# Router weights stationary in four column groups, a norm split between VectorE and ScalarE by chunk, and two groups of transposes moved behind the ranks

## The chip, the core and the metric

The program runs on one core of one Trainium2 chip. The metric is the device time of one launch in microseconds (us); lower is better. TensorE (PE) multiplies, VectorE (DVE) and ScalarE (ACT) work on the results, GpSimd (POOL) does side work and issues some DMAs, SyncE (SP) issues the weight loads.

## What is computed

One step of a two-layer decoder for 256 prompt tokens and 32 sample tokens (8 sequences of 4), model width 1024, all in fp32. Every sub-layer is `x += gate * f(RMSNorm(x) * (1 + scale) + shift)`, where shift, scale and gate come from a conditioning vector: one for all prompt tokens, one for each sample sequence. There are four such norms:

- norm 0 feeds a mixer of attention and RWKV-7 heads,
- norm 1 feeds a dense SwiGLU of hidden width 2816,
- norm 2 feeds a mixer that averages over trailing windows of 2, 4, 8 and 16 tokens,
- norm 3 feeds a mixture of 8 experts of hidden width 3584, of which each token takes two:

```
logits = einsum('btd,de->bte', h, router_w) + router_b
top_v, top_i = top_k(logits, 2);  gates = softmax(top_v)
y = sum over e of combine[e] * swiglu(h, wg[e], wu[e], wd[e])
```

## The kernel before

Activations are held transposed: `xT` and `hT` are 128 partitions by 8 chunks (`DC`) of 288 tokens (`N`, 256 prompt then 32 sample). Weights stream through a ring of six 2 MB slots by DMAs that SP issues in order (`load`, later `moe_round`). Every engine runs one hand-written list of instructions in order, and semaphores join the lists; `do(...)` on VectorE also makes the engine wait for its own result before the next instruction, `me.give(...)` doesn't. Eight PSUM banks are handed out in turn by `banks.open`, which waits until the bank's last reader is done.

**A norm.** `mean_square(i)` sums the squares on TensorE. In `mean_of(i)` (L2171) VectorE takes the mean to `rstd`, ScalarE's `root(i)` (L1834) makes the inverse root by Ln and Exp, each with a table load, and VectorE then multiplies all of `xT` by `rstd` in one instruction over 2304 columns (L2175). `modulated(i)` (L2180) scales and shifts the sample columns (L2183, L2184), and then the 256 prompt columns of each chunk in one instruction (L2187, eight of them), whose semaphore `h_ready` lets the consumer take chunk c. TensorE's `hidden(0)` behind norm 1 waits for chunks one by one; behind norm 2 VectorE, POOL and TensorE wait for all eight, and POOL also for `pbuf_copied`, which ScalarE gives after two copies behind `root(2)`.

**Behind norm 2.** VectorE averages the prompt (L2589 to L2600), POOL the samples (L2710 to L2719); then TensorE multiplies by `pool_w` and VectorE adds the result to `xT`, chunk by chunk.

**Behind norm 3.** TensorE computes the logits with `hT` as stationary operand and the router's 8 columns as moving one: three blocks of tokens (128, 128, 32) by eight chunks. It then transposes `hT` to rows in six groups of four transposes (L1781, banks `ht0` to `ht5`; group n holds block n//2), which ScalarE copies to `htok`. VectorE adds the router's bias (L2614), takes the top two and marks them in `pick` (L2623). TensorE waits for `picked`, forms every token's rank in its expert (`rank`), and transposes `xT` to rows in six more groups (`xb0` to `xb5`, L1799), which ScalarE copies too. All twelve copies (`htok_ready` 12) must be done before `moe_gather`, which sorts tokens by expert with one-hot products: part 0 for the first 288 places, part 1 for the next. Meanwhile VectorE turns the ranks into places (`moe_number`), writes the plan of the experts (`moe_plan`), makes the one-hots of part 1 and copies part 0 out of PSUM (L1089); TensorE's part 1 needs those banks. POOL clears padding (L2729) once six groups of `hT` rows are transposed. Then a loop over the experts streams their weights.

The four-group form of a product is there before in `ada`: a stationary operand of 32 columns, chunk c written to PSUM partitions 32*(c%4) onward, the four partial sums copied out and added by a product with the constant `fold`.

Of the kernel before, what the change touches and what calls it, by code (L numbers as in the profile page):

```python
# [10 lines left out]
ALU = mybir.AluOpType  # L11
ACT = mybir.ActivationFunctionType
AX = mybir.AxisListType

P = 128
D = 1024
DC = D // P
NP, NB, NT = 256, 8, 4
NS = NB * NT
N = NP + NS  # L20
BLK = [(0, 128), (128, 128), (256, 32)]
# [9 lines left out]
NE, FE = 8, 3584  # L31
# [151 lines left out]
class Named:  # L183
# [5 lines left out]
    def __call__(self, name):  # L189
        if name not in self.made:  # L190
# [5 lines left out]
ONCE = {  # L196
    "vector": ("vec_copied vec2_copied lf_abs lf_one last_ready rp_mixed kk_scaled rk_ready negF_ready cum_ready "
               "packed k_ready q_ready vs_ready pb_ready pk_ready um_read sas_ready ys_ready gn_centred "
               "mix_ready exts_zero ext_done picked top_ready placed planned numbered weighted y2 y0 y1"),
    "scalar": ("siluc c_copied lf_exp lf_ln wl_tanh gl_sigmoid kk_squared kk_rooted qk_squared qk_rooted "  # L200
               "so_copied fst_copied gn_squared gn_rooted gate_spread top_exped scaled2 scaled0 scaled1"),
    "tensor": ("c_turned vec_turned vec2_turned lf_turned last_turned um_mm so_mm fst_mm route_mm rank_mm"),
    "gpsimd": ("vrow_zero silucT_zero last_zero lf_spread hats s0t_scaled tables_zero pad_zero"),
}


# [36 lines left out]
def spread(ap, axis, n):  # L243

    ap = ap.unsqueeze(axis)
    shape = list(ap.shape)
    shape[axis] = n
    return ap.to_broadcast(shape)
# [30 lines left out]
def build_program(nc, a, y_p, y_s, k_p, k_s, v_p, v_s, lf_p, lf_s, st_p, st_s, sh_p, sh_s, pool_p, pool_s):  # L279

    ctx = ExitStack()
    with ctx:
        def sb(name, shape, dt=F32):
            return ctx.enter_context(nc.sbuf_tensor(name, shape, dt))

        s = Named(nc, ctx)
        once = Once(s)
# [9 lines left out]
        banks = Banks([ctx.enter_context(nc.psum_tensor(f"bank{i}", [P, 512], F32)) for i in range(8)])  # L297
# [4 lines left out]
        def K(name, rows=P):  # L302
            at, n = CONST[name]
            return const[0:rows, at:at + n]
# [3 lines left out]
        xT, hT, tmpT, yT = (wide[:, DC * N * i:DC * N * (i + 1)].rearrange("p (c t) -> p c t", c=DC) for i in range(4))  # L308
        modT = [sb(f"modT{i}", [P, 48, 9]) for i in range(2)]
        gainT = [sb(f"gainT{i}", [P, DC, 9]) for i in range(4)]  # L310
        silucT = sb("silucT", [P, DC, 32])
        vT = sb("vT", [P, 3, P])
        rstd = sb("rstd", [P, N])
        low = sb("low", [P, 3 * HW])
        w2, a2, g2 = (low[0:r, HW * i:HW * (i + 1)] for i, r in enumerate((LORA, LORA, GLORA)))
        fbias = sb("fbias", [H, 1])
        routerw = sb("routerw", [P, DC, NE])
        routerb = sb("routerb", [P, NE])
        pages = sb("pages", [1, NB * NPG], I32)
        ring = sb("ring", [P, SLOTS * SLOT])  # L320
# [134 lines left out]
            return t.rearrange("p n (c a) k -> p n c a k", a=2)[:, :, :, a, :]  # L455

        small = sb("small", [P, 64])

        NPLAN = ITEMS + 1
        plan = ring[0:1, 4 * SLOT + 3 * DC * P:4 * SLOT + 3 * DC * P + 4 * NPLAN + 8].bitcast(I32)  # L460
# [38 lines left out]
        logit = R.cut(3, NE)  # L499
# [7 lines left out]
        placed = R.cut(3, 2, NE)  # L507
# [23 lines left out]
        seat, upper, shift = R.cut(NE), R.cut(NE), R.cut(NE)  # L531
# [588 lines left out]
        def _(pe):  # L1120
            def mm(out, lhsT, rhs, start, stop):
                return pe.matmul(out, lhsT, rhs, start=start, stop=stop, skip_group_check=True)  # L1122
# [4 lines left out]
            b = banks.open(pe, "c", once("c_copied"))  # L1127
            for c in range(DC):
                last = pe.transpose(b[:, 9 * c:9 * c + 9], scrow[0:9, P * c:P * (c + 1)], ident[0:9, 0:9])
# [3 lines left out]
            for n, (blk, c0, nc_) in enumerate(XJOBS):  # L1133
                w = BLK[blk][1]
                b = banks.open(pe, f"x{n}", (s("x_copied"), n + 1))
# [43 lines left out]
            b = banks.open(pe, "vec", once("vec_copied"))  # L1179
# [25 lines left out]
            n = 0  # L1205
# [561 lines left out]
            mean_square(3)  # L1767


            b = banks.open(pe, "route", (s("logits"), 3))  # L1770
            for blk, (t0, w) in enumerate(BLK):
                for c in range(DC):
                    if blk == 0:
                        pe.wait_ge(s("h_ready"), 3 * DC + c + 1)
                    last = mm(b[0:w, NE * blk:NE * (blk + 1)], hT[:, c, t0:t0 + w], routerw[:, c, :], c == 0, c == DC - 1)
            last.then_inc(once.give("route_mm"), 1)
            for n in range(6):
                t0, w = BLK[n // 2]
                b = banks.open(pe, f"ht{n}", (s("htok_ready"), n + 1))
                for c in range(4):  # L1780
                    last = pe.transpose(b[0:w, P * c:P * (c + 1)], hT[:, 4 * (n % 2) + c, t0:t0 + w], ident)  # L1781
                last.then_inc(s("ht_mm"), 1)

            pe.wait_ge(*once("picked"))
            b = banks.open(pe, "rank", once("placed"))
# [5 lines left out]
            for e in range(3):  # L1791
                we = BLK[e][1]
                last = mm(b[0:P, 3 * NE:4 * NE], K("ones")[0:we, 0:P], pick[0:we, e, :], e == 0, e == 2)
            last.then_inc(once.give("rank_mm"), 1)
            for n in range(6):
                t0, w = BLK[n // 2]
                b = banks.open(pe, f"xb{n}", (s("htok_ready"), n + 7))
                for c in range(4):
                    last = pe.transpose(b[0:w, P * c:P * (c + 1)], xT[:, 4 * (n % 2) + c, t0:t0 + w], ident)  # L1799
                last.then_inc(s("ht_mm"), 1)  # L1800
# [4 lines left out]
        def _(act):  # L1805
# [23 lines left out]
            def inverse_root(v, sem):  # L1829

                me.step(act.activation(v, v, ACT.Ln), chain)
                me.give(act.activation(v, v, ACT.Exp, scale=-0.5), sem)

            def root(i):  # L1834
                act.wait_ge(s("ms_read"), i + 1)
                inverse_root(rstd[:, :], s("rooted"))

            square_all(0)
            root(0)
# [244 lines left out]
            act.wait_ge(s("mix_stored"), 16 * CACHE_STORES)  # L2084
            square_all(1)
            root(1)
            for n in range(FF // P):
                act.wait_ge(s("gate_mm"), n + 1)
                if n >= 2:
                    act.wait_ge(s("act_ready"), n - 1)  # L2090
                me.give(act.activation(ffsilu[:, n % 2, :], banks[f"gate{n}"][:, 0:N], ACT.Silu), s("silu_ready"))  # L2091
                if n >= 4 and (n % 4 == 3 or n == FF // P - 1):
                    ada(1, 2 * (n // 4) - 2)
                    ada(1, 2 * (n // 4) - 1)
            ada(1, 10)
            ada(1, 11)
            square_all(2)
            root(2)
            for half in range(2):
                act.wait_ge(s("pb_mm"), half + 1)  # L2100
                act.wait_ge(*once("exts_zero"))
                me.give(act.activation(exts[:, 4 * half:4 * half + 4, :, 1:16],
                                       banks[f"pb{half}"][:, 0:480].rearrange("p (c b r) -> p c b r", c=4, r=PBUF),
                                       ACT.Copy), s("pbuf_copied"))
# [9 lines left out]
                copy(dst[0:w, 512 * (n % 2):512 * (n % 2 + 1)], banks[f"gr{n}"][0:w, :], s("hl_copied"))  # L2114
            square_all(3)
            root(3)
            act.wait_ge(*once("ext_done"))
            for n in range(6):
                w = BLK[n // 2][1]
# [19 lines left out]
        def _(dve):  # L2139
# [4 lines left out]
            def do(ins, sem=None):  # L2144
                me.step(ins, sem or chain)
# [15 lines left out]
            def mod(i, part):  # L2161

                at = 24 * (i % 2) + 8 * part
                return modT[i // 2][:, at:at + 8, :]
# [6 lines left out]
            def mean_of(i):  # L2171
                dve.wait_ge(s("ms_ready"), i + 1)
                do(TS(rstd[:, :], banks[f"ms{i}"][:, 0:N], 1.0 / D, RMS_EPS, ALU.mult, ALU.add), s("ms_read"))
                dve.wait_ge(s("rooted"), i + 1)
                do(TT(hT[:, :, :], xT[:, :, :], spread(rstd[:, :], 1, DC), ALU.mult))  # L2175

            def by_seq(ap):
                return ap.rearrange("p c (b t) -> p c b t", t=NT)
# [1 line left out]
            def modulated(i):  # L2180

                hs = by_seq(hT[:, :, NP:N])
                do(TT(hs, hs, spread(gainT[i][:, :, 1:9], 3, NT), ALU.mult))  # L2183
                do(TT(hs, hs, spread(mod(i, 0)[:, :, 1:9], 3, NT), ALU.add))  # L2184
                for c in range(DC):
                    v = hT[:, c, 0:NP]
                    me.give(TS(v, v, gainT[i][:, c, 0:1], mod(i, 0)[:, c, 0:1], ALU.mult, ALU.add), s("h_ready"))  # L2187

            def residual(src, gate_, j):
# [420 lines left out]


            dve.wait_ge(*once("route_mm"))
            for blk, (_, w) in enumerate(BLK):
                me.give(TT(logit[0:w, blk, :], banks["route"][0:w, NE * blk:NE * (blk + 1)], routerb[0:w, :], ALU.add), s("logits"))  # L2614
            dve.wait_ge(s("logits"), 3)
            for blk, (_, w) in enumerate(BLK):
                do(dve.max(top[0:w, blk, :], logit[0:w, blk, :]))
# [18 lines left out]
        def _(pool):  # L2636
            me = Counted(pool)
            me.step(pool.memset(vrow[:, 1:3, :], 0.0), once.give("vrow_zero"))
            me.step(pool.memset(silucT[:, :, :], 0.0), once.give("silucT_zero"))
            for dst, src in vector_rows()[1]:  # L2640
                pool.dma_start(dst, src).then_inc(s("vec2_loaded"), 16)

# [99 lines left out]
        def _(sp):  # L2742
# [13 lines left out]
            for g in range(4):  # L2756
                load(g)
            small_loads = [(w2[:, :], a["rwkv_w2"][0]), (a2[:, :], a["rwkv_a2"][0]), (g2[:, :], a["rwkv_g2"][0]),
                           (fbias[:, :], a["fox_f_bias"].rearrange("o h -> h o")),
                           (routerw[:, :, :], a["moe_router_w"][0].rearrange("(c p) e -> p c e", p=P)),  # L2760
                           (routerb[:, :], a["moe_router_b"].to_broadcast([P, NE])),
                           (pages[:, :], a["page_table"].rearrange("b j -> (b j)").unsqueeze(0))]
            for dst, src in small_loads:
                sp.dma_start(dst, src).then_inc(s("small_loaded"), 16)
            for g in range(4, MIX_TILE):
# [97 lines left out]
```

## Time and profile before

| | |
|---|---|
| median of 3 runs | 1833.42 us (1832.2 to 1835.81) |
| the profiled execution | 1833.56 us, span 1831.7 us |
| TensorE busy | 1671.6 us, 91% of the span |
| VectorE, ScalarE, POOL busy | 362.6, 230.2, 90.2 us |
| mean granted TensorE clock | 0.955 of full |
| HBM read | 472.13 MB, 262 GB/s over the span |

The time of an execution is its span on the core and some 2 us around it. Busy times are of the whole program and say little of a single stage; the stages of this change lie at 388 to 395 us (norm 1), 691 to 717 us (norm 2 and the pooling) and 725 to 781 us (norm 3, router, gather). A granted clock of 1.00 is 2.4 GHz, 0.50 is 1.2 GHz. A product in fp32 appears as two matmul records, a transpose as one.

### The profile page before, as it was taken

What the parts mean: (1) busy time and instruction counts of PE and PEld (TensorE: products, weight loads), DVE (VectorE), ACT (ScalarE), POOL (GpSimd) and SP (SyncE); (2) the same over time, 40 slices, a digit from 0 to 9 for tenths busy, and PEclk for the clock granted to TensorE, in tenths of its full rate; (3) what the DMA queues carried; (4) which work ended last, traced back from release to release, by engine and by line L of the source; (5) the groups of instructions that cost most, each with busy time, mean ns of one, the idle gap of its engine ahead of it and who ended that gap; (6) DMA issues with size and microseconds to landing.
All of it is one profiled execution on the core that took longest, in us unless ns stands there. A gap on an engine that the chain in (4) does not pass through costs nothing.

```text
span 1831.7 us, 28188 instructions
## 1 busy us (share of the span) xinstructions
PE 1671.6 (91%) x11184; PEld 1228.8 (67%) x11185; DVE 362.6 (20%) x779; ACT 230.2 (13%) x458; POOL 90.2 (5%) x142
## 2 busy tenths in 40 slices
PE   5999799889999995977999999999999999999873
PEld 3677676667777774732678798698779678877321
DVE  2225754520111138510000000100001000001002
ACT  2014333210000013200100000100000100000001
POOL 4000420100000004000000000000000000000001
PEclk8999899899999998788999999999999999999987
DMA  9762234732665553059979879899999999999994
GB/s 337 255 238 92 85 97 95 268 125 94 227 230 207 193 194 142 1 210 389 392 242 336 317 286 332 300 348 357 349 342 367 345 317 350 377 348 340 393 387 179
DMA packets 234963, 480.19 MB, mean 262 GB/s; under 512 B 16320, under 2 KB 90436, under 8 KB 234756
## 3 DMA queue, kind: packets, MB, share of 16 engines
q1 hardware_dynamic: 229259, 470.47, 71.7%
q0 software_dynamic: 4080, 5.44, 1.0%
q10 hardware_dynamic: 1552, 3.28, 0.5%
q8 instruction: 52, 0.85, 0.2%
q14 instruction: 20, 0.16, 0.0%
HBM read 472.13 MB, written 7.38 MB: 262 GB/s over the span
## 4 chain that ended last, share of the span: by engine, by line
PE 81%; DMA 7%; DVE 5%; SPq 3%; issue 2%; ACT 1%; ACTq 0%; DVEq 0%
PE bank L1122 79%; DMA ring<-in_moe_w_up 5%; DMA ring<-in_ada_w 1%; SPq L2772 1%; SPq L2779 1%; SPq L2754 1%; DVE wide L2175 0%; DVE wide L2596 0%; DMA ring<-in_state_rwkv 0%; PE bank L728 0%; DVE ring L2458 0%; PE bank L1781 0%; ACT other L761 0%; PE bank L1308 0%; SPq L2803 0%
## 5 line engine op out<-in xcount | busy, mean ns | idle before, releaser
L1122 PE MATMUL bank<-wide,ring 128*128 128x144 f32 (+4 forms) x4560 | 686.7, 317 | 16.5 <-DVE wide L2187 9.3
L1122 PEld LDWEIGHTS bank<-wide,ring 128*128 128x128 f32 (+2 forms) x4560 | 608.1, 183 | 100.0 <-issue 33.9
L1122 PE MATMUL bank<-ring 128*64 128x512 f32 (+4 forms) x1824 | 294.2, 477 | 40.4 <-DMA ring<-in_moe_w_up 26.8
L1122 PE MATMUL bank<-other,ring 128*128 128x144 f32 (+3 forms) x1760 | 269.4, 321 | 0.0
L1122 PEld LDWEIGHTS bank<-other,ring 128*128 128x128 f32 (+1 forms) x1760 | 245.5, 187 | 24.1 <-issue 5.0
L1122 PEld LDWEIGHTS bank<-ring 128*64 128x64 f32 (+2 forms) x1824 | 118.8, 147 | 196.2 <-issue 188.3
L1122 PE MATMUL bank<-ring,other 128*64 128x512 f32 x560 | 128.0, 596 | 8.4 <-ACT other L761 8.4
L834 DVE TENSOR_TENSOR other<-other,bank 64x512 f32<-64x512 f32 (+1 forms) x40 | 24.5, 613 | 442.0 <-ACT other L758 442.0
L1122 PEld LDWEIGHTS bank<-ring,other 128*64 128x64 f32 x560 | 38.4, 137 | 75.4 <-issue 64.3
L852 DVE TENSOR_TENSOR other<-other,bank 128x288 f32<-128x288 f32 (+3 forms) x48 | 20.9, 436 | 339.2 <-PE bank L1122 313.0
L1122 PEld LDWEIGHTS bank<-const,other 64*128 64x128 f32 (+3 forms) x624 | 54.4, 165 | 34.3 <-issue 27.8
L758 ACT ACTIVATE other<-bank 64x512 f32<-64x512 f32 (+1 forms) x40 | 21.6, 540 | 394.5 <-PE bank L1122 382.6
L771 ACT ACTIVATE other<-bank 128x288 f32<-128x288 f32 (+3 forms) x48 | 18.9, 396 | 350.1 <-PE bank L1122 331.5
L1122 PE MATMUL bank<-const,other 64*128 64x64 f32 (+4 forms) x624 | 61.4, 262 | 1.0 <-DVE other L834 0.7
L1810 ACT ACTIVATE other<-bank 128x512 f32<-128x512 f32 (+6 forms) x71 | 35.6, 527 | 180.4 <-PE bank L1122 147.4
L1122 PE MATMUL bank<-ring,silucT 128*32 128x512 f32 x384 | 50.0, 653 | 5.9 <-DMA ring<-in_ada_w 5.9
L2733 POOL TENSOR_TENSOR small<-const 128x1 f32<-128x1 f32 x1 | 0.2, 193 | 1061.8 <-DMA expert_rows<-ring 1061.8
L2553 DVE TENSOR_TENSOR other<-other,bank 128x288 f32<-128x288 f32 x22 | 10.0, 454 | 163.7 <-PE bank L1122 163.7
L2091 ACT ACTIVATE other<-bank 128x288 f32<-128x288 f32 x22 | 9.0, 410 | 217.4 <-PE bank L1122 217.4
L1122 PE MATMUL bank<-other 128*128 128x288 f32 (+3 forms) x128 | 33.2, 437 | 2.9 <-DVE other L977 1.8
L761 ACT ACTIVATE other<-bank 128x256 f32<-128x256 f32 (+1 forms) x40 | 14.3, 357 | 157.1 <-PE bank L1122 157.1
L1122 PEld LDWEIGHTS bank<-other 128*128 128x128 f32 (+2 forms) x128 | 22.2, 205 | 12.5 <-issue 3.2
(361 smaller groups left out, 859.8 us busy)
## 6 DMA issues: line engine op xcount, KB each, us to landing
ring<-in_moe_w_gate SPq DMA_DIRECT2D x32, 2048.0 KB, 8.2
ring<-in_moe_w_up SPq DMA_DIRECT2D x32, 2048.0 KB, 12.8
ring<-in_moe_w_down SPq DMA_DIRECT2D x32, 2048.0 KB, 16.7
ring<-in_ada_w SPq DMA_DIRECT2D x24, 2048.0 KB, 11.4
ring<-in_moe_w_gate SPq DMA_DIRECT2D x32, 1536.0 KB, 11.2
ring<-in_moe_w_up SPq DMA_DIRECT2D x32, 1536.0 KB, 14.9
ring<-in_moe_w_down SPq DMA_DIRECT2D x32, 1536.0 KB, 16.5
ring<-in_w_in SPq DMA_DIRECT2D x5, 2048.0 KB, 9.2
```

What stands on the lines that cost most here:

```text
L758: act.activation(sg[0:HALF, part, 0:P * n], B[part][HALF:P, 0:P * n], ACT.Silu).then_inc(s("moe_silu"), 2)
L761: act.activation(eaT_few[:, j0:j0 + n, :], B[TURN + part][:, 0:n * HALF].rearrange("p (j q) -> p j q", j=n), ACT.Copy).then_inc(s("moe_sil ...
L771: act.activation(sg[:, p % 2, 0:w], B[2 * (p % 2)][:, 0:w], ACT.Silu).then_inc(s("moe_silu"), 3 if p == 3 else 1)
L834: dve.tensor_tensor(ea[0:HALF, part, 0:P * n], sg[0:HALF, part, 0:P * n], B[part][0:HALF, 0:P * n], ALU.mult)\
L852: dve.tensor_tensor(eaT[:, 2 * p:2 * p + n, 0:k], sg[:, p % 2, 0:n * k].rearrange("p (c q) -> p c q", c=n), B[2 * (p % 2) + 1][:, 0:n * k] ...
L1122: return pe.matmul(out, lhsT, rhs, start=start, stop=stop, skip_group_check=True)
L1810: me.give(act.activation(out, in_, ACT.Copy), sem)
L2091: me.give(act.activation(ffsilu[:, n % 2, :], banks[f"gate{n}"][:, 0:N], ACT.Silu), s("silu_ready"))
L2553: do(TT(ffact[:, i % 2, n % 4, :], ffsilu[:, n % 2, :], banks[f"up{n}"][:, 0:N], ALU.mult), s("act_ready"))
L2754: sp.dma_start(dst, src).then_inc(s(f"slot{place_of(g)}"), 16)
L2772: return sp.value_load(pages[0:1, NPG * q + j:NPG * q + j + 1], min_val=0, max_val=a["cache_fox_k"].shape[1] - 1)
L2779: sp.dma_start(dst, src).then_inc(s(sem), 16)
```

## The change

- Norms 1 to 3: no instruction over all of `hT`. While ScalarE makes the root, VectorE multiplies the samples by their gain; after it, the samples by `rstd`, and adds their shift. For each chunk, VectorE multiplies the prompt columns by gain and `rstd` in one instruction with two tensor inputs and ScalarE's `shifted(i)` adds the shift as a bias and gives `h_ready`. Norm 0 stays.
- Router: `routerw` is padded with zeros to 32 columns (a POOL memset at the start, for which SP waits before the small loads). Eight products, one for each chunk as it comes, with 32 stationary columns and all 288 tokens moving, into four column groups; VectorE copies the bank to `router_part`, and three products with `fold` give the logits. Group 0 of the `hT` transposes stands ahead of the wait for that copy, groups 1 to 3 behind the logits, groups 4 and 5 behind the ranks.

```
+    b = banks.open(pe, "route", once("part_copied"))
+    for c in range(DC):
+        pe.wait_ge(s("h_ready"), 3 * DC + c + 1)
+        last = mm(b[32 * (c % 4):32 * (c % 4) + 32, 0:N], routerw[:, c, :], hT[:, c, :], c < 4, c >= 4)
     last.then_inc(once.give("route_mm"), 1)
...
+    rows_of_h(0)
+    pe.wait_ge(*once("part_copied"))
+    b = banks.open(pe, "logit", (s("logits"), 3))
+    for blk, (t0, w) in enumerate(BLK):
+        last = mm(b[0:w, NE * blk:NE * (blk + 1)], router_part[:, t0:t0 + w], K("fold")[:, 0:NE], True, True)
+    last.then_inc(once.give("logit_mm"), 1)
+    for n in range(1, 4):
+        rows_of_h(n)
     pe.wait_ge(*once("picked"))
...
     last.then_inc(once.give("rank_mm"), 1)
+    rows_of_h(4)
+    rows_of_h(5)
...
+    def shifted(i):
+        shift = modT[i // 2][:, 24 * (i % 2):24 * (i % 2) + 8, :]
+        for c in range(DC):
+            act.wait_ge(s("h_scaled"), DC * (i - 1) + c + 1)
+            v = hT[:, c, 0:NP]
+            me.give(act.activation(v, v, ACT.Identity, bias=shift[:, c, 0:1]), s("h_ready"))
...
     def mean_of(i):
...
+        if i:
+            hs = by_seq(hT[:, :, NP:N])
+            do(TT(hs, by_seq(xT[:, :, NP:N]), spread(gainT[i][:, :, 1:9], 3, NT), ALU.mult))
         dve.wait_ge(s("rooted"), i + 1)
-        do(TT(hT[:, :, :], xT[:, :, :], spread(rstd[:, :], 1, DC), ALU.mult))
+        if i == 0:
+            do(TT(hT[:, :, :], xT[:, :, :], spread(rstd[:, :], 1, DC), ALU.mult))
...
     def modulated(i):
...
+        if i:
+            do(TT(hT[:, :, NP:N], hT[:, :, NP:N], spread(rstd[:, NP:N], 1, DC), ALU.mult))
+        else:
+            do(TT(hs, hs, spread(gainT[i][:, :, 1:9], 3, NT), ALU.mult))
         do(TT(hs, hs, spread(mod(i, 0)[:, :, 1:9], 3, NT), ALU.add))
         for c in range(DC):
             v = hT[:, c, 0:NP]
+            if i:
+                me.give(STT(v, xT[:, c, 0:NP], gainT[i][:, c, 0:1], rstd[:, 0:NP], ALU.mult, ALU.mult), s("h_scaled"))
+                continue
             me.give(TS(v, v, gainT[i][:, c, 0:1], mod(i, 0)[:, c, 0:1], ALU.mult, ALU.add), s("h_ready"))
...
     dve.wait_ge(*once("route_mm"))
+    do(dve.tensor_copy(router_part, banks["route"][:, 0:N]), once.give("part_copied"))
+    dve.wait_ge(*once("logit_mm"))
```

`root(1)`, `root(2)` and `root(3)` on ScalarE are each followed by `shifted` of the same norm.

## Rows read from the trace of the kernel before

**Rows 1.** the page: span, and bytes moved per second in 40 slices
```profile
span 1831.7 us, 28188 instructions
...
GB/s 337 255 238 92 85 97 95 268 125 94 227 230 207 193 194 142 1 210 389 392 242 336 317 286 332 300 348 357 349 342 367 345 317 350 377 348 340 393 387 179
```

**Rows 2.** the chain of waits in order of time (start us, us, what)
```profile
391.10 2.57 DVE wide L2175
...
395.18 295.86 PE bank L1122 x1360
...
732.69 7.92 PE bank L1122 x48
...
745.44 1.81 PE bank L1122 x18
...
766.84 0.47 DVE wide L1089
```

**Rows 3.** timeline of norm 1 (start us, us, engine, line; in brackets idle before)
```profile
394.62 2.68 DVE L2187 TENSOR_SCALAR wide<-wide,gainT,modT 128x256 f32<-128x256 f32 x8
...
395.18 7.02 PE L1122 MATMUL bank<-wide,ring 128*128 128x288 f32 x18 [6.97 <-DVE wide L2187]
```

**Rows 4.** groups by form, VectorE, then ScalarE (busy us, mean ns | idle)
```profile
L2187 DVE TENSOR_SCALAR wide<-wide,gainT,modT 128x256 f32<-128x256 f32 x32 | 10.7, 406 | 0.1
...
L2191 DVE SCALAR_TENSOR_TENSOR wide<-wide,modT 128x256 f32<-128x256 f32 x8 | 3.9, 485 | 0.3
...
L1089 DVE COPY wide<-bank 128x288 f32<-128x288 f32 x8 | 3.4, 453 | 8.2 <-PE bank L1122 8.1
...
L1919 ACT ACTIVATE ring<-ring,small 128x256 f32<-128x256 f32 x8 | 3.6, 500 | 10.3 <-DVE small L2393 10.3
```

**Rows 5.** windows: busy of PE, PEld, DVE, ACT, POOL; PEclk, DMA share, GB/s
```profile
393.00:394.00 1.00, 0.00 (x0) 0.00 (x0) 0.96 (x2) 0.00 (x0) 0.00 (x0) 0.62 0.00 0
395.10:398.00 2.90, 2.82 (x6) 2.14 (x7) 2.19 (x7) 0.00 (x0) 0.00 (x0) 0.50 0.00 0
400.00:402.00 2.00, 2.00 (x9) 1.52 (x8) 0.00 (x0) 0.25 (x1) 0.00 (x0) 0.98 0.00 0
743.00:745.20 2.20, 2.20 (x14) 1.87 (x13) 0.39 (x3) 1.50 (x4) 0.00 (x0) 0.59 0.00 0
770.00:774.00 4.00, 4.00 (x14) 3.01 (x13) 1.58 (x9) 0.72 (x2) 0.00 (x0) 0.74 0.00 0
795.00:800.00 5.00, 5.00 (x28) 2.02 (x26) 0.68 (x1) 0.59 (x1) 0.00 (x0) 1.00 0.18 25
```

**Rows 6.** timeline of norm 2's pooling stage
```profile
700.49 1.23 DVE L2589 COPY other<-wide 128x2048 f32<-128x2048 f32 x1
...
700.58 1.39 POOL L2710 COPY other<-wide 128x256 f32<-128x256 f32 x1 [347.24 <-DVE wide L2187]
...
702.06 4.25 POOL L2714 TENSOR_TENSOR other<-other 128x1216 f32<-128x1216 f32 x1
...
704.28 2.58 DVE L2596 SCALAR_TENSOR_TENSOR wide<-wide 128x512 f32<-128x512 f32 x1
```

**Rows 7.** timeline from the router to the gather
```profile
740.54 4.90 PE L1781 MATMUL bank<-const,wide 128*128 128x128 f32 x24
740.72 0.30 DVE L2614 TENSOR_TENSOR low<-bank,routerb 128x8 f32<-128x8 f32 x3 [5.92 <-PE bank L1122]
...
743.08 0.18 DVE L2623 TENSOR_TENSOR low<-low 128x24 f32<-128x24 f32 x1
...
745.57 1.27 POOL L2729 MEMSET wide<- 128x1408 f32 x1 [23.35 <-PE bank L1781]
...
747.93 2.98 ACT L1810 ACTIVATE other<-bank 128x512 f32<-128x512 f32 x6 [1.82 <-PE bank L1799]
...
751.01 13.13 PE L1122 MATMUL bank<-other 128*128 128x288 f32 x48 [1.00 <-DVE other L977]
```

**Rows 8.** timeline of TensorE, one four-group product at the low clock
```profile
35.97 3.64 PE L1122 MATMUL bank<-ring,silucT 128*32 128x512 f32 x16 [3.33 <-DMA ring<-in_ada_w]
```

More of the change, by code:

```diff
@@ L198 @@
                "packed k_ready q_ready vs_ready pb_ready pk_ready um_read sas_ready ys_ready gn_centred "
-               "mix_ready exts_zero ext_done picked top_ready placed planned numbered weighted y2 y0 y1"),
+               "mix_ready exts_zero ext_done part_copied picked top_ready placed planned numbered weighted y2 y0 y1"),
     "scalar": ("siluc c_copied lf_exp lf_ln wl_tanh gl_sigmoid kk_squared kk_rooted qk_squared qk_rooted "
                "so_copied fst_copied gn_squared gn_rooted gate_spread top_exped scaled2 scaled0 scaled1"),
-    "tensor": ("c_turned vec_turned vec2_turned lf_turned last_turned um_mm so_mm fst_mm route_mm rank_mm"),
-    "gpsimd": ("vrow_zero silucT_zero last_zero lf_spread hats s0t_scaled tables_zero pad_zero"),
+    "tensor": ("c_turned vec_turned vec2_turned lf_turned last_turned um_mm so_mm fst_mm route_mm logit_mm rank_mm"),
+    "gpsimd": ("vrow_zero silucT_zero routerw_zero last_zero lf_spread hats s0t_scaled tables_zero pad_zero"),
 }
@@ L316, in build_program @@
         fbias = sb("fbias", [H, 1])
-        routerw = sb("routerw", [P, DC, NE])
+        routerw = sb("routerw", [P, DC, 32])
         routerb = sb("routerb", [P, NE])
@@ L457, in build_program @@
         small = sb("small", [P, 64])
+        router_part = tmpT[:, 0, :]
         NPLAN = ITEMS + 1
@@ L1767, in _, with rows_of_h @@
             mean_square(3)
[L1770 to L1775, printed above, removed]
+            b = banks.open(pe, "route", once("part_copied"))
+            for c in range(DC):
+                pe.wait_ge(s("h_ready"), 3 * DC + c + 1)
+                last = mm(b[32 * (c % 4):32 * (c % 4) + 32, 0:N], routerw[:, c, :], hT[:, c, :], c < 4, c >= 4)
             last.then_inc(once.give("route_mm"), 1)
-            for n in range(6):
+            def rows_of_h(n):
                 t0, w = BLK[n // 2]
@@ L2086, in _ @@
             root(1)
+            shifted(1)
             for n in range(FF // P):
@@ L2098, in _ @@
             root(2)
+            shifted(2)
             for half in range(2):
@@ L2116, in _ @@
             root(3)
+            shifted(3)
             act.wait_ge(*once("ext_done"))
@@ L2182, in modulated @@
                 hs = by_seq(hT[:, :, NP:N])
-                do(TT(hs, hs, spread(gainT[i][:, :, 1:9], 3, NT), ALU.mult))
+                if i:
+                    do(TT(hT[:, :, NP:N], hT[:, :, NP:N], spread(rstd[:, NP:N], 1, DC), ALU.mult))
+                else:
+                    do(TT(hs, hs, spread(gainT[i][:, :, 1:9], 3, NT), ALU.mult))
                 do(TT(hs, hs, spread(mod(i, 0)[:, :, 1:9], 3, NT), ALU.add))
@@ L2612, in _ @@
             dve.wait_ge(*once("route_mm"))
+            do(dve.tensor_copy(router_part, banks["route"][:, 0:N]), once.give("part_copied"))
+            dve.wait_ge(*once("logit_mm"))
             for blk, (_, w) in enumerate(BLK):
-                me.give(TT(logit[0:w, blk, :], banks["route"][0:w, NE * blk:NE * (blk + 1)], routerb[0:w, :], ALU.add), s("logits"))
+                me.give(TT(logit[0:w, blk, :], banks["logit"][0:w, NE * blk:NE * (blk + 1)], routerb[0:w, :], ALU.add), s("logits"))
             dve.wait_ge(s("logits"), 3)
@@ L2639, in _ @@
             me.step(pool.memset(silucT[:, :, :], 0.0), once.give("silucT_zero"))
+            me.step(pool.memset(routerw[:, :, :], 0.0), once.give("routerw_zero"))
             for dst, src in vector_rows()[1]:
@@ L2759, in _ @@
                            (fbias[:, :], a["fox_f_bias"].rearrange("o h -> h o")),
-                           (routerw[:, :, :], a["moe_router_w"][0].rearrange("(c p) e -> p c e", p=P)),
+                           (routerw[:, :, 0:NE], a["moe_router_w"][0].rearrange("(c p) e -> p c e", p=P)),
                            (routerb[:, :], a["moe_router_b"].to_broadcast([P, NE])),
                            (pages[:, :], a["page_table"].rearrange("b j -> (b j)").unsqueeze(0))]
+            sp.wait_ge(*once("routerw_zero"))
             for dst, src in small_loads:
```

## The prediction

> **What bounds the kernel now.** I read the page first, then the chain of waits in order of time, then the timeline of the stretches that the change touches, and last the windows with the granted clock. The profiled execution took 1833.56 us, span 1831.7 [rows 1]; that is 0.14 above the median of three runs and within their spread, so I sum against it and correct nothing. A change of over 0.2% (3.7 us) is about what can be told from none.
>
> The chain is TensorE nearly throughout: 295.86 us in one piece behind norm 1 [rows 2]. Three pieces are not: the norms, where TensorE waits for VectorE, and the way from the router to the gather, a chain TensorE - VectorE - TensorE - VectorE. There the memory is quiet: slice 17 of 40 moves 1 GB/s [rows 1], since the first round's weights have landed and nothing more can load until TensorE frees a slot; at 795 to 800 us the DMA share is only 0.18 [rows 5]. So a microsecond gained before 795 brings the whole expert loop forward, its weight stream included. I expect no part of the gain to be lost there.
>
> **Norm 1.** T is the moment at which VectorE goes on after the root, 391.10. Before, T is followed by 2.57 [rows 2], two small instructions until 394.62, 0.46 each, and eight chunks; TensorE resumes at 395.18, T + 4.08 [rows 3]. After, one small instruction has moved into VectorE's wait for the root, two remain (0.92), then the first product with two tensor inputs: 0.485 by the row of that form from SBUF [rows 4], then ScalarE with a per-partition operand on 256 columns, 0.50 [rows 4], and about 0.04 and 0.15 for the two hand-overs: T + 2.1. Gain **2.0** (1.6 to 2.2). A table load for Identity, were one needed, would run in the 1.4 us in which ScalarE waits for the first chunk, so I charge none unless it lasts longer; Silu's load behind the shifts has TensorE's first group of products over it.
>
> Pace: VectorE's eight single-input chunks took 2.68 though one lasts 0.406 [rows 3, 4], so back to back they overlap by 0.08; I give the new form 0.405 per chunk (0.33 to 0.485). ScalarE keeps up with that. TensorE needs about twice 0.47 per chunk at the low clock [rows 5], so only the first chunk counts.
>
> The clock: it fell at 393.2 (0.62 on average from 393 to 394), 5.0 us after TensorE's last record (395.18 - 6.97 [rows 3]), and came back at 400.0 [rows 5]: 4.8 us of products at 1.2 GHz, worth 2.4. After the change TensorE resumes at 393.2, just at the fall, five microseconds into the gap as before. It may keep the clock (2.4) or not (0). I take the middle, **1.2**.
>
> **Norm 2.** Here everybody waits for the last chunk: before at T + 6.20 (394.62 + 2.68 in norm 1 [rows 3]), after at 0.92 + 0.485 + 7 x 0.405 + 0.54 = T + 4.78. Gain 1.4, less a hand-over of 0.07. But the next stage is two engines taking turns: VectorE's L2596 started at 704.28 and took 2.58, ending 0.55 after POOL's L2714 (702.06 + 4.25 = 706.31) [rows 6], and so it goes in all four levels. POOL starts behind two ScalarE copies that now stand behind the shifts, so POOL starts no earlier than before. It still is ready before VectorE's first long addition ends, which is what POOL's own L2714 seems to wait out, so the pair should move as a whole: **1.35**. If POOL's start decides, 0; if the pace is 0.33, 1.9.
>
> **Norm 3 and router.** In norm 3, T = 728.6: 732.69 [rows 2] less the 4.08 of norm 1. The last chunk is ready at T + 4.78 = 733.4; TensorE has taken the others as they came, and ends two records later. The row for a four-group product: 16 records of 512 columns in 3.64 at the low clock [rows 8], 0.23 each, so four overlap. The last pair is in one group and can't overlap: about 0.5 each for 288 columns, 734.7 with both hand-overs. Copy of the bank 0.453 [rows 4], 735.3. Group 0 of the transposes fits under it (4 of 0.20). The three products with fold are six records; the nearest row is the router's own, 48 in 7.92 [rows 2], 0.165 each: 1.0, so the bias starts at 736.55 instead of 740.72 [rows 7]. If the groups didn't overlap, 16 records of 0.64 would end at 741 and this gain would be gone.
>
> From the bias to `picked` is 743.08 + 0.18 - 740.72 = 2.54 [rows 7]: 739.1. Before, this was not the limit: 24 transposes at 0.20 (4.90 [rows 7]) held the ranks until 745.44 [rows 2]. Now twelve stand in this stretch, done at 738.9. Ranks start at 739.25, 6.2 earlier. They took 1.81 at the high clock [rows 2]; at the low one 18 x 0.165 = 2.97. Gain at their end (747.25 before) 5.05 or 6.2; I take **5.6**.
>
> **Ranks to gather.** What is late next? VectorE: it needs 766.84 - 747.25 = 19.6 us from the ranks to the copy of part 0 [rows 2], unchanged instructions. TensorE must have finished part 0 by then. Before, it started 3.8 behind the ranks, when ScalarE's six copies ended (747.93 + 2.98), and took 13.13 [rows 7]: 16.9. Now eight copies of 0.5 and 32 transposes stand there: start at 4.9 with the high clock, 6.5 if the clock rises only during the transposes; end at 18.0 to 19.6. Just covered: cost **0**. If that cover goes, each later microsecond is paid in full.
>
> POOL's memset of 1.27 waits for six transposed groups [rows 7]. It ran while VectorE was idle; now it starts about 0.9 behind the ranks, under VectorE's placing. If VectorE is held by it as by L2714, the rest of it (0.9) is paid; if not, nothing. I take **-0.5**. The Trainium skill ("SBUF — State Buffer", "Who interferes with whom") says that a VectorE instruction with two SBUF inputs contends with a GpSimd instruction that reads SBUF, not with one that only writes; rows 6 show a reading one, which agrees, and none here shows a memset. By it the sum would be up to 0.5 better.
>
> Costed at nothing: the new memset of `routerw` (POOL at 1.4 us; SP reaches its wait some 17 us later), POOL's row loads behind it (0.3 later by the rate of the 1.27 us memset [rows 7], and not used for tens of us), the two bank openings (their readers are long done).
>
> **Sum.** 2.0 + 1.2 + 1.35 + 5.6 - 0.5 = 9.65; 1833.56 - 9.65 = 1823.9, forecast **1824.0**. Best case 2.2 + 2.4 + 1.9 + 6.2 = 12.7, 1820.9; with a little scatter 1820.3. Small case: no clock gain, no gain in norm 2, 5.05 for the ranks, 0.9 for the memset, 2.4 of uncovered gather: 1.6 + 5.05 - 0.9 - 2.4 = 3.35, 1830.2.
>
> **Rivals.**
>
> *A, late gather.* The clock stays low past the transposes. Products of 128 rows then brought it back after 4.8 us in norm 1, and from the end of the first copy, 767.3 [rows 2], to 771.9 (0.74 from 770 to 774 [rows 5]). Transposes end 6.5 + 0.9 behind the ranks, the gather takes 13.13 + 2.4, end 22.9 against 19.6: 3.3 lost. With the ranks at 5.05: 2.0 + 0 + 1.35 + 5.05 - 0.5 - 3.3 = 4.6, **1829.0**. For it: the fold products and ranks are small, and the router's small products before didn't raise the clock in their 7.9 us [rows 2]. Against it: before, the clock rose at 744.8 (0.59 from 743 to 745.2 [rows 5]), when TensorE had done nothing but transposes for 4.3 us. The skill ("TensorE: Matmul & The Clock Gate", "Part 4: PE-mode transpose") says that the full clock doesn't engage for transposes; that would make A the outcome. The trace disagrees in that row, and the measurement decides. Chance 0.16.
>
> *B, no gain.* The earlier start is given back in the expert loop because its weights limit it. For it: 300 to 390 GB/s there [rows 1]. Against it: the stream is idle before 795 and starts when TensorE frees a slot. About 1833.5. Chance 0.05.
>
> *C, slower.* The clock stays low through the whole gather. Decided at the end of part 0: 48 records of 0.47 (6 in 2.82 [rows 5]) are 22.6, end 7.4 + 22.6 = 30 against 19.6, 10.4 lost; part 1, of as many records, would take 22.6 too, against 13.13 and 2.4: 7.1 more. 2.0 + 1.35 + 5.05 - 0.5 - 17.5 = -9.6: **1843.2**. Both rises above speak against it. Chance 0.03.
>
> *D, no overlap* of the column groups (the change would not do what it says): the router ends at 741, ranks near 745.3 at the low clock, 1.0 late at their end: 2.0 + 1.35 - 1.0 - 0.5 - A's 3.3 = -1.45, **1835.0**. Rows 8 are against it. Chance 0.03.
>
> The forecast's own group has 0.73 and all of it is faster by over 0.2%; A lies with most of its weight there too (0.15). Faster 0.87, with 0.01 taken off for scatter; within 0.2% 0.09 (B, D and a little of A); slower 0.04 (C and that scatter). The range 1820.3 to 1830.5 holds the forecast's group and A and leaves out B, C, D and the tails, some 0.15.
>
> **What would show it.** Right: L2175 only once in the program; TensorE resumes 2.1 us after VectorE in norm 1; the copy L2589 starts 4.85 after the root's end in norm 2; the bias 8 us behind norm 3's T (12.1 before); VectorE's L1089 19.6 to 20.5 behind the ranks. Wrong: a table load between root and first shift on the path, TensorE's part 0 ending behind VectorE's one-hots (A), or the expert loop longer than 1 us more than before (B).

## The result and the profile after

The changed kernel takes 1857.51 us (median, 1854.72 to 1858.48); the kernel before, timed beside it, 1832.81. Ratio 1.0131, 95% interval 1.0113 to 1.0148: **slower by 24.7 us**. I had forecast 1824.0 and a range up to 1830.5, with 0.04 for slower.

Here is the chain of waits of the changed kernel, in order of time (start us, us, what), at the places of [rows 2, 3, 6] and on into the expert loop.

```profile
390.24 0.45 ACT rstd L1843
...
392.88 294.99 PE bank L1123 x1360
...
695.87 1.24 DVE other L2621
...
726.09 3.87 PE bank L1123 x16
...
734.06 2.08 PE bank L1123 x18
...
756.12 0.47 DVE wide L1090
...
770.51 8.25 issue
778.76 8.57 PE bank L1123 x32
...
1181.60 1.50 issue
...
1437.32 11.91 issue
...
1514.73 5.30 issue
...
1713.22 12.07 issue
```

Up to 778.76 everything came as worked out. The ranks start at 734.06 where they started at 745.44 [rows 2], the copy at the gather is at 756.12 instead of 766.84, and the first product of the expert loop is 10.4 us earlier than in the kernel before, whose chain has at these places:

```profile
789.16 19.37 PE bank L1122 x94
...
1188.10 1.41 issue
...
1442.05 1.45 issue
...
1697.71 1.42 issue
```

The gaps at 1181.60, 1437.32 and 1713.22 (before: 1188.10, 1442.05, 1697.71) stand where TensorE goes back to the loop's head, ahead of its third, fourth and fifth expert. The second, third and fourth are the heavy ones, with many tokens; the gap at 1514.73 lies between the first two rounds of the fourth.

The loss is in the expert loop, which neither the change nor my sum touched: from its first product to the end of the span 1042.54 us before and 1077.84 after. The windows of these two stretches, before and then after (length; busy us and count of PE, PEld, DVE, ACT, POOL; granted clock, DMA share, GB/s):

```profile
789.16:1831.70 1042.54, 962.76 (x6200) 705.14 (x6200) 81.60 (x141) 71.83 (x153) 5.80 (x7) 0.97 0.92 334
```
```profile
778.76:1856.60 1077.84, 972.93 (x6200) 714.50 (x6200) 81.60 (x141) 71.93 (x153) 5.80 (x7) 0.95 0.89 323
```

The work is the same, 6200 products and the same counts on every engine. TensorE stands still 25.1 us longer (104.9 for 79.8) and is busy 10.2 us longer, at a mean granted clock of 0.95 for 0.97. What it waits for in the loop (us in total, times, longest), before and then after:

```profile
PE bank L1122 <- DMA ring<-in_moe_w_up: 26.8, 6, 5.8
PE bank L1122 <- issue: 20.7, 6, 7.9
```
```profile
PE bank L1123 <- issue: 48.6, 7, 12.8
PE bank L1123 <- DMA ring<-in_moe_w_up: 25.2, 7, 5.7
```

The waits for weights are no longer than before. The whole difference stands under "issue": nothing that the profile follows released TensorE. The window from 1437.3 to 1449.2 (columns as above) shows the DMA engines full and the granted clock falling in the gap, and the next row that it is still coming back afterwards; products behind such a gap run slower for a while, and TensorE is busy longer.

```profile
1437.30:1449.20 11.90, 0.00 (x0) 0.00 (x0) 0.01 (x1) 0.00 (x0) 0.00 (x0) 0.63 1.04 398
1449.20:1461.00 11.80, 11.77 (x76) 11.78 (x77) 0.45 (x1) 0.41 (x1) 0.00 (x0) 0.79 0.24 99
```

A queue that I had not read answers what TensorE waited for. These are two lines of the pages (engines' busy us and instruction counts; DMA queue: packets, MB, share), first before, then after, and last the queues of the changed kernel in the window 1434 to 1452 alone:

```profile
PE 1671.6 (91%) x11184; PEld 1228.8 (67%) x11185; DVE 362.6 (20%) x779; ACT 230.2 (13%) x458; POOL 90.2 (5%) x142
...
q8 instruction: 52, 0.85, 0.2%
```
```profile
PE 1676.7 (90%) x11158; PEld 1231.4 (66%) x11159; DVE 358.9 (19%) x780; ACT 239.9 (13%) x482; POOL 89.5 (5%) x143
...
q8 instruction: 64, 1.05, 0.2%
```
```profile
q1 hardware_dynamic: 2619, 6.18, 90.8%
q10 hardware_dynamic: 331, 0.85, 11.9%
q8 instruction: 2, 0.03, 0.7%
```

q8 carries instructions, 16,384 B to a packet. The kernel before has 52 such packets, the last at 1236.9 us; the changed one has 64, with twelve at 1438.6 and later. TensorE's own sequencer, read from the trace's records, stands still around the two packets of that window:

```
                start us   ns
branch (L932)    1434.90  6331   the loop's way back to its head; packet at 1438.6
5 instructions   1441.29  ...    the head's first five
(nothing)        1442.1 to 1446.85   packet at 1444.4
4 instructions   1446.85  ...    the rest of the head
```

So a border between two fetched blocks lay behind the fifth of the nine instructions that open each expert, and both halves had to be fetched again. The program explains the border: a product is four instructions (two weight loads and two multiplies, as the counts show: 26 fewer of each for 13 fewer products). The change takes 13 products, 52 instructions, out of TensorE's code ahead of the loop and adds one wait, so the loop's code begins 51 instructions earlier. The Trainium skill ("Advanced Engine Details and Errata", "ISA Cache") says that TensorE's instruction memory has 128 KB in lines of 16 KB, 256 instructions each; the packets agree with the line. In those units the loop, 1715 instructions by the program, begins at 251 after, five ahead of the border, and began 51 further on before, at 46 of the next block.

### The profile page after: what moved, and what is told of

Its sections match the earlier page's. It is cut to its first block, busy times and chain, and to the rows that moved or that the text cites. A ratio compares the mean times of both kernels' runs of the same rounds, so it can differ in the third digit from the quotient of the medians.

```text
span 1856.6 us, 28164 instructions
## 1 busy us (share of the span) xinstructions
PE 1676.7 (90%) x11158; PEld 1231.4 (66%) x11159; DVE 358.9 (19%) x780; ACT 239.9 (13%) x482; POOL 89.5 (5%) x143
## 4 chain that ended last, share of the span: by engine, by line
PE 80%; DMA 7%; DVE 5%; issue 4%; SPq 3%; ACT 1%; ACTq 0%; DVEq 0%
PE bank L1123 79%; DMA ring<-in_moe_w_up 5%; DMA ring<-in_ada_w 1%; SPq L2808 1%; SPq L2815 1%; SPq L2789 0%; DVE wide L2628 0%; PE bank L729 0%; SPq L2839 0%; ACT L1843 0%; DVE ring L2490 0%; ACT other L762 0%; PE bank L1309 0%; DMA ring<-in_state_rwkv 0%; ACT wide L1855 0%
## 5 line engine op out<-in xcount | busy, mean ns | idle before, releaser
L1123 PEld LDWEIGHTS bank<-wide,ring 128*128 128x128 f32 (+2 forms) x4560 | 615.2, 185 | 114.3 <-issue 48.8
L1123 PE MATMUL bank<-ring 128*64 128x512 f32 (+4 forms) x1824 | 296.8, 480 | 49.9 <-DMA ring<-in_moe_w_up 25.2
L1821 ACT ACTIVATE other<-bank 128x512 f32<-128x512 f32 (+6 forms) x71 | 35.3, 527 | 164.2 <-PE bank L1123 147.7
L1123 PE MATMUL bank<-wide,const 128*128 128x288 f32 (+1 forms) x82 | 28.0, 486 | 4.0 <-ACT wide L1838 2.1
```

Of the source, the lines that this page charges most:

```text
L1821: me.give(act.activation(out, in_, ACT.Copy), sem)
```

## The experiments

**Theory 1**: the loss is instruction fetches, caused by where the loop's code lies. **Theory 2**: the earlier start meets the weight stream in another phase. **Theory 3**: the longer code of the other engines, or another order of experts. The first four runs move TensorE's code alone, by waits on a semaphore that was passed long ago (two calls make one instruction; e1's page counts 28215 instructions for the changed kernel's 28164, 51 more):

```diff
+            for n in range(51):           # e1; 8 in e2, 4 in e3; 205 in the kernel before for e4
+                pe.wait_ge(s("h_ready"), 3 * DC + 1)
+                pe.wait_ge(s("h_ready"), 3 * DC + 1)
             moe_tensor(pe, mm)
```

> The changed kernel with 51 waits on long-satisfied semaphores (102 calls, two to an instruction) put into TensorE's code just ahead of the gather, where TensorE stands idle for over 10 us. They do nothing but push the expert loop's code back to where the kernel before had it against the 256-instruction (16 KB) blocks in which instructions are fetched. Theory 1 (the lost 35 us are TensorE's instruction fetches: the shorter router code moved the loop onto a block border): about 1822.5 us (1820 to 1826), the TensorE gaps at the three heavy experts back at about 1.5 us, 52 packets on the instruction queue. Theory 2 (the loop starts 10.4 us earlier and meets the weight transfers in another phase): 1857. Theory 3 (the longer instruction streams of ScalarE and VectorE, or another order of the experts): 1857.

Measured: **1821.92 us**, ratio to before 0.9944 (0.9927 to 0.9961). The gaps and the packets are those of the kernel before (chain of e1), and there are 52 packets:

```profile
1430.52 1.45 issue
...
1686.19 1.42 issue
```

> The changed kernel with 8 such waits at the same place. In the changed kernel the fetch border falls between the 5th and 6th instruction of the loop's head (a fetch there held TensorE up twice in a row); 8 more put the whole head behind the border. Theory 1: 1820 to 1826 us and 52 packets or fewer. Theories 2 and 3: 1857.

Measured: 1824.63 us, 0.9963 (0.9951 to 0.9976), 52 packets.

> The changed kernel with 4 such waits: one instruction of the loop's head stays ahead of the border, so that the loop still touches one block more. Theory 1: still about 1857 us (1850 to 1862), and 64 packets, 4 instructions away from e2. If a few waits at this place help for another reason (a later start of the gather, say), e3 would be as fast as e2.

Measured: 1854.26 us, 1.0126 (1.0109 to 1.0142). The kernel with four waits is 30 us slower than the one with eight. It has 64 packets, TensorE's sequencer stands still for 5.7 us behind the first instruction of an expert's head (1439.18 to 1444.84), and the chain has these gaps:

```profile
1435.16 19.20 issue
...
1708.27 12.84 issue
```

> The kernel before with 205 such waits ahead of its gather (a stretch in which its TensorE waits for the tables for about 20 us; 205 take about 11): its loop code then lies against the blocks as in the changed kernel (256 less 51), and nothing else is changed. Theory 1: the first 770 us as before, then the same gaps at the heavy experts: 1857 to 1870 us, about 65 packets. Theories 2 and 3: 1833.

Measured: 1881.97 us, 1.0279 (1.0261 to 1.0298). The gaps of the changed kernel appear in the kernel before, to 0.2 us (chain of e4), with 65 packets:

```profile
769.02 27.52 PE bank L1122 x96
...
1460.83 11.91 issue
...
1538.06 5.34 issue
...
1736.47 12.22 issue
```

It is 12 us above what I expected, and that is my padding: from the ranks' end (745.95) to part 0 of the gather 23.07 us passed, 19.3 more than before, or some 0.09 us for a wait where I had reckoned 0.05. So part 0 of the gather, at 751.01 before [rows 7], began at 769.02 and the loop at 805.40. The loop itself took 1075.80, as in the changed kernel. Theories 2 and 3 fall: with the early start the loss is gone (e1), and without the change it is there (e4).

What about the place costs? **1a**: the loop touches eight blocks, one more than stay resident. **1b**: the border cuts the loop's head. **1c**: it grows with what lies in the eighth block. Most waits now stand in TensorE's idle time between ada weights:

```diff
                 last.then_inc(s("folded"), 1)
+                for n in range(12 if layer == 0 else 0):   # e5; 7 in e6; 19 in e9 and e12
+                    pe.wait_ge(s("ada_copied"), k + 1)
+                    pe.wait_ge(s("ada_copied"), k + 1)
```

> The changed kernel with 150 more waits (12 after each of the 12 first folds, where TensorE waits for ada weights anyway, and 6 ahead of the gather). The loop, 1715 instructions by the program, then begins at 145 in its block: its head lies whole inside one block, but its end lies some 68 instructions into an eighth block. Theory 1a (what costs is that the loop touches eight blocks, one more than can stay resident): 1850 to 1870 us and over 60 packets. Theory 1b (what costs is a loop head cut in two by a border): about 1823 us, 52 packets.

Measured: 1831.71 us, 0.9997 (0.9988 to 1.0007), 55 packets.

> The same with 90 more waits: the loop begins at 85, its head is whole, and only its last 8 or so instructions lie in an eighth block. Theory 1a: slow as e5 (1850 to 1870 us). Theory 1b: about 1823 us. With e1 (51 waits, seven blocks, fast) it brackets the border at the loop's other end.

Measured: 1833.69 us, 1.0012 (1.0003 to 1.0021), 53 packets. Neither theory had this: eight blocks cost one stall (e5 7.27 us at 1433.40, e6 8.85 at 1177.18, 1.4 to 1.5 at the other two returns to the head), and a loop about 7 us longer than e1's, not 35. The loop also starts 2 us later than e1's; whether the waits took that isn't shown, since e10 below, without the waits among the ada products, starts as late.

> The changed kernel with 235 more waits (19 after each of the first 12 folds, 7 ahead of the gather): the loop begins at 230, its head (20 instructions) still whole, 153 instructions lie in the eighth block (the changed kernel: 174, with a cut head). e5 and e6 had 68 and 8 instructions there, a whole head, and one stall of 7 to 9 us in place of three. Theory 1b (the cut head costs most): 1828 to 1836 us, gaps at one heavy expert alone, 52 to 56 packets. Theory 1c (the cost grows with what lies in the eighth block): 1848 to 1860 us, gaps at two or three experts, over 60 packets.

Measured: 1835.06 us, 1.0014 (1.0005 to 1.0023), 55 packets: 1c falls.

> The changed kernel with 245 more waits: the loop begins at 240, so that the border falls behind its 16th instruction: the 9 instructions that open an expert are whole, and the border cuts those that open a round. e9 (230, border behind both heads) had a loop of 1053 us and 55 packets; the changed kernel (251, border inside the first nine) 1078 us and 64. If the first nine must be whole: as e9, 1833 to 1838 us, about 55 packets. If either head must be whole: 1855 to 1863 us, over 60 packets. The waits themselves cost about 2 us.

Measured: 1839.98 us, 1.0047 (1.003 to 1.0063): 2 us above the first case, but with its 55 packets. In e9 and e12 one stall is left, between the first two rounds of the second heavy expert; e12's sequencer stands still there at the branch and once more, for 5.3 us, behind the sixth of the instructions that open a round. Chain of e9, then of e12:

```profile
1248.20 4.71 issue
```
```profile
1249.80 9.86 issue
```

The loop's length, from its first product to the end of the span, against where its code begins:

| kernel | begins at | blocks touched | border cuts | packets | loop us |
|---|---|---|---|---|---|
| e2, e10, before, e7, e8, e1, e11 | 3, 19, and 46 for the rest | 7 | no head | 52 | 1044.8, 1046.4, 1042.3 to 1043.8 |
| e6, e5, e9 | 85, 145, 230 | 8 | no head | 53, 55, 55 | 1049.9, 1049.4, 1053.2 |
| e12 | 240 | 8 | a round's head | 55 | 1060.0 |
| after, e4, e3 | 251, 251, 255 | 8 | an expert's head | 64, 65, 64 | 1077.8, 1075.8, 1074.3 |

The last runs ask what the change itself is worth. In e7 the kernel before has the norms' part alone; in e8 the router's part alone, with e1's 51 waits; e10 is e1 with 24 waits; e11 undoes one edit in e1:

```diff
             last.then_inc(once.give("logit_mm"), 1)
-            for n in range(1, 4):
+            for n in range(1, 6):
                 rows_of_h(n)
...
             last.then_inc(once.give("rank_mm"), 1)
-            rows_of_h(4)
-            rows_of_h(5)
```

> The kernel before with the split of the norms alone; TensorE's code is that of the kernel before, instruction for instruction. By the traces the changed kernel began the router 6.6 us earlier (726.09 against 732.69), so if the three norms' gain is passed on whole: about 1826.3 us (1824.5 to 1828.5), 52 packets. If the expert loop or the weight transfers absorb an earlier start: 1831 to 1833.

Measured: 1824.96 us, 0.9963 (0.9953 to 0.9974), 52 packets.

> The kernel before with the router's part alone (weights stationary in column groups, the fold, two groups of h rows behind the ranks), and 51 waits ahead of the gather so that the loop lies as in the kernel before. By the traces the ranks began 11.4 us earlier in the changed kernel and the router 6.6, so the router's part should be 4.8 us up to the ranks and 4 us at the gather: about 1828.6 us (1827 to 1830.5), 52 packets. If the memset of the router's weights, or a late gather, takes it back: 1832 to 1834.

Measured: 1828.13 us, 0.9985 (0.9977 to 0.9994), 52 packets. The parts' gains add up to e1's within their intervals.

> The changed kernel with 24 waits ahead of the gather: the loop begins at 19, seven blocks. For every theory left this is as e1 and e2: 1820 to 1825 us, 52 packets. It says which of the two is nearer to what the change is worth where the loop lies well.

Measured: 1827.55 us, 0.9971 (0.9961 to 0.9981): above all theories. Norm 1's inverse root ends 2.8 us later than e1's, though the code up to there is the same, and its loop is 4.1 longer with no other gap at the heavy experts. Three kernels that differ only in the number of waits (e1, e2, e10) lie up to 5.6 us apart, so a few microseconds between two of them tell nothing; what makes them differ was not settled.

> The kernel of e1 with the last two groups of h rows transposed ahead of the ranks again. TensorE stood idle for 1.25 us ahead of the ranks in e1, and the two groups take 1.05: by this the ranks start no later and the time stays at 1822 (1820 to 1825). If the groups stood in the way (they and the ranks' wait in one line): the ranks start 1.05 us later, 1823.

Measured: 1821.82 us, 0.9936 (0.9924 to 0.9948). Moving the last two groups behind the ranks is worth nothing measurable, and a microsecond could not be told here: TensorE waits for `picked` anyway. e1 and e11 are the fastest versions, both faster than the two kernels.

## Why the prediction was wrong

The step that failed is a sentence of the first part: "a microsecond gained before 795 brings the whole expert loop forward, its weight stream included. I expect no part of the gain to be lost there." The gain was brought forward, 10.4 us; then 35.3 were lost (1077.84 less 1042.54). Among the things costed at nothing, what was missing was TensorE's own code: 13 products fewer move all code behind them, and the one loop of the kernel lies there. Rival B's sign (a loop more than 1 us longer) did show, but its mechanism did not: the waits for weights went from 26.8 to 25.2. Rival C, the slower one, was about another stretch and did not happen.

The terms of the sum, against the changed kernel's own rows:

- **Norm 1**, 2.0: from the root's end to TensorE 390.69 to 392.88, 2.19; before 391.01 to 395.18, 4.17. Gain 1.98.
- **Clock**, 1.2: the piece behind norm 1 took 294.99 for 295.86 [rows 2], 0.87; e7 294.93, and e8, without the norms' part, 295.71. It was neither of the two cases: the granted clock was 0.50 from 392.9 to 395.9, and 1.00 from 396.1 on.
- **Norm 2**, 1.35: the root's end to the copy 4.86 (4.85 forecast) for 6.31, gain 1.45. The pooling stage moved as a whole: from that copy to the end of norm 3's root 28.0 us in both.
- **Router to the ranks' end**, 5.6: from norm 3's root VectorE goes on at 724.00 and the ranks end at 736.14, 12.14; before 728.62 to 747.25, 18.63. Gain 6.5, a little over the upper case of 6.2: the column groups overlapped (16 records in 3.87 us) and the ranks had the high clock (1.00 from 734 to 736.2).
- **Ranks to the copy**, 0 and -0.5 for the memset: 19.98 for 19.59, a loss of 0.39. It is the memset's. In these rows of the timeline (POOL, then VectorE) the first one-hot, L977, starts inside it and takes 0.75, where the next of its form and shape takes 0.37:

```profile
737.24 1.27 POOL L2764 MEMSET wide<- 128x1408 f32 x1 [19.64 <-PE bank L1781]
```
```profile
737.92 0.75 DVE L977 TENSOR_SCALAR other<-const,low 128x288 f32<-128x288 f32 x1
...
739.26 0.37 DVE L977 TENSOR_SCALAR other<-const,low 128x288 f32<-128x288 f32 x1
```

  In e11, where the transposes are back ahead of the ranks and POOL's memset (731.89 to 733.16) is over before the ranks end, the same one-hot takes the 0.37, and the way from the ranks to the copy 19.63:

```profile
736.00 0.37 DVE L977 TENSOR_SCALAR other<-const,low 128x288 f32<-128x288 f32 x1
```

  The Trainium skill's rule that I weighed there ("SBUF — State Buffer", "Who interferes with whom") is about a VectorE instruction with two SBUF inputs. L977 has one tensor input, so these rows neither bear that rule out nor contradict it.

One reading was off and changed no term: 0.74 from 770 to 774 [rows 5] puts the clock's return in rival A at 772.1, not 771.9.

Forecast 9.65, measured 10.4 at the loop's start; and the three kernels that differ from the changed one only by waits and whose loop lies in seven blocks, e1, e2 and e10, take 1821.92, 1824.63 and 1827.55 where I had said 1824.0. Of the sum every term came within 0.9 us of its forecast; what it left out was over three times as large as the whole sum.

Rival A's low clock did not show in the changed kernel's profile, but it does in e1, whose instructions are the same up to the waits ahead of the gather. The 24 transposes of `xT`, in the changed kernel and in e1, and the windows around them (columns as above):

```profile
736.95 2.78 PE L1810 MATMUL bank<-const,wide 128*128 128x128 f32 x24
```
```profile
736.30 4.45 PE L1810 MATMUL bank<-const,wide 128*128 128x128 f32 x24
```
```profile
737.00:739.70 2.70, 2.70 (x25) 2.36 (x23) 2.42 (x9) 2.70 (x7) 1.27 (x1) 1.00 0.00 0
```
```profile
736.60:740.00 3.40, 3.40 (x18) 3.16 (x17) 3.12 (x9) 2.70 (x6) 1.26 (x1) 0.50 0.00 0
```

Rival A's loss did not come with it: in e1 the first copy of part 0, at 755.46, starts 19.97 us behind the ranks, for 19.98 in the changed kernel. The same code had the high clock in one profile and the low one in the other, so that it was high in the changed kernel's was luck; the cover that the prediction costed at nothing held either way.

## What to carry to other kernels

Where a kernel has a loop whose code is larger than a few fetch blocks, count what a change adds to or takes from that engine's instructions ahead of the loop, and read the instruction queue's packets and the "issue" gaps in the loop before and after: an edit can be right in every stage and lose more in code that it doesn't touch. The remedy here was 51 waits in idle time (e1), or eight (e2). When a comparison of two versions goes against the stages that were changed, move the code by a few instructions before you believe it.

## What the hardware showed that I had not expected

- A fetched block's packet itself takes about 1.1 us in the trace, but TensorE stood still 6.3 us for the first and 4.8 for the second in the gap at 1437.32, while the DMA share was 1.04. That it is the weight stream which makes the fetch slow was not tried.
- The price depends sharply on the place: one instruction of an expert's head ahead of the border (e3) costs about as much as five (after), and none (e2) costs nothing. Why a cut expert's head brings twelve fetches more and a cut round's head only three was not settled. From the figures of the Trainium skill ("Advanced Engine Details and Errata", "ISA Cache"), 128 KB in lines of 16 KB, one would estimate that eight blocks just stay resident. The packets agree for e6, which touches eight and fetches nothing after 1186.0 us, but not for the changed kernel, which touches eight too and fetches twelve from 1438.6 on. The kernel before, with seven, fetched ten blocks after the loop's start, nine of them with the second and third expert, the first to run the two heavy bodies of the loop, and none later. The figure alone doesn't give the price.
- The gaps cost twice: in the loop TensorE stood still 25 us longer and was busy 10 us longer, at a lower mean granted clock.
